# The last expert of a routed layer: another engine adds the stored rows, and the ending goes bank by bank

## The diff under test

GpSimd's multiplications and additions go. VectorE does each of the eight pieces in one operation, two in each of chunks 2 to 5 of the last expert: one after the chunk's second conversion, one after its sixth. For this its loop over the chunks is written out. The last chunk's down products go bank by bank: all of MB0's, then all of MB1's. `y_hi`, `y_lo`, the scatter and the last additions follow in the order of banks, each with its own signal, and the filler matmuls ahead of the scatter (`keep_warm`) go.

The declarations are left out; `y_in` holds the places of the four row blocks, `nat[:, 0, :], nat[:, 1, :], sig[:, 1, :], nat[:, 0, :]`, as before.

```diff
--- before.py
+++ after.py
...
@@ -608,37 +606,18 @@
 
                     pool.wait_ge(y_landed, last_job * 16 + 64)
                     pool.sem_inc(waited, 1)
-                    y_in = (nat[:, 0, :], nat[:, 1, :], sig[:, 1, :], nat[:, 0, :])
 
                     def bring(n):
                         pool.dma_start(y_in[n], y_rows[n * P:(n + 1) * P, :]).then_inc(y_back, 16)
 
                     for n in range(3):
                         bring(n)
-                    pool.wait_ge(dve_step, base[("gates", 1, 0)][2] + STAGE_SHAPES["gates"][2])
-                    for i in range(8):
-                        n, c = divmod(i, 2)
-                        t = n % 2
-                        cs = slice(c * 512, (c + 1) * 512)
-                        if i == 0:
-                            pool.wait_ge(y_back, 48)
-                        if i == 2:
-                            pool.wait_ge(y_added, 2)
-                            bring(3)
-                        if i == 6:
-                            pool.wait_ge(y_back, 64)
-                        pool.wait_ge(unit_used, last_job * N_FFN + (MOE0 + Y_ADD + 3 * i))
-                        pool.sem_inc(waited, 1)
-                        part = y_in[n][:, cs]
-                        pool.tensor_scalar(part, part, weight[:, n // 2, t:t + 1], None, ALU.mult).then_inc(y_scaled, 1)
-                        pool.wait_ge(y_scaled, i + 1)
-                        if n > 1:
-                            pool.wait_ge(y_added, i - 3)
-                        pool.tensor_tensor(x[:, t, cs], x[:, t, cs], part, ALU.add).then_inc(y_added, 1)
+                    pool.wait_ge(y_added, 2)
+                    bring(3)
                     pool.wait_ge(gains_in, 32)
                     for c in range(2):
                         cs = slice(c * 512, (c + 1) * 512)
-                        pool.wait_ge(last_added, c + 1)
+                        pool.wait_ge(last_added, 2 * c + 1)
                         pool.tensor_tensor(nat[:, 0, cs], x[:, 0, cs], gain_row[:, cs], ALU.mult).then_inc(gained, 1)
 
 
@@ -1122,14 +1101,14 @@
             def scatter():
 
                 pe.wait_ge(pickT_made, 1)
-                pe.wait_ge(y_lo_made, 1)
-                for t in range(NT):
-                    for c in range(2):
+                for c in range(2):
+                    pe.wait_ge(y_lo_made, c + 1)
+                    cs = slice(c * 512, (c + 1) * 512)
+                    for t in range(NT):
                         bank = (MB[2 + c], PB[1 + 2 * c])[t]
-                        cs = slice(c * 512, (c + 1) * 512)
                         pe.matmul(bank[:, :], pickT[:, t * P:(t + 1) * P], y_hi[:, cs], start=True, stop=False)
-                        last = pe.matmul(bank[:, :], pickT[:, t * P:(t + 1) * P], y_lo[:, cs], start=False, stop=True)
-                last.then_inc(scattered, 1)
+                        pe.matmul(bank[:, :], pickT[:, t * P:(t + 1) * P], y_lo[:, cs], start=False, stop=True
+                                  ).then_inc(scattered, 1)
 
             pe.wait_ge(zeroed, 1)
             layer_body(0, 0)
@@ -1160,14 +1139,28 @@
                 ffn_loop(MOE0, job * NF, NF + job * NF, src, 1, lambda: pe.wait_ge(y_taken, job + 1), None if final else ids)
                 if final:
                     turn_back()
+                    down_by_bank(MOE0 + 40, job * NF, NF + job * NF + (NF - 1))
                 else:
                     turn_rows(job + 1)
-                down(MOE0 + 40, job * NF, NF + job * NF + (NF - 1), 1, True)
+                    down(MOE0 + 40, job * NF, NF + job * NF + (NF - 1), 1, True)
+
+            def down_by_bank(u, turns, c):
+
+                for cc in range(2):
+                    cs = slice(cc * 512, (cc + 1) * 512)
+                    for i in range(2):
+                        if cc == 0:
+                            pe.wait_ge(aT_lo_made, c * 2 + (i + 1))
+                            lo_ready(u + i, turns)
+                        hi, lo = (row_view(w[slot_of(u + i)]) for w in (w_hi, w_lo))
+                        for k in range(2):
+                            last = product(MB[cc][:, :], (aT_hi[:, 2 * i + k, 0:P], aT_lo[:, 2 * i + k, 0:P]),
+                                           (hi[:, k, cs], lo[:, k, cs]), False, i == 1 and k == 1)
+                    last.then_inc(y_done, 1)
 
             with pe.Fori(0, last_job) as job:
                 expert(job, False)
             expert(last_job, True)
-            keep_warm(PB[0], WARM_END)
             scatter()
 
 
@@ -1505,12 +1498,11 @@
             job = last_job
             act_e.wait_ge(r_e_made, job + 1)
             ffn_points(MOE0, job * NF, NF + job * NF, 1, take_back, True)
-            act_e.wait_ge(unit_used, last_job * N_FFN + (MOE0 + N_FFN))
             for c in range(2):
-                last = act_e.activation(y_hi[:, c * 512:(c + 1) * 512], MB[c][:, :], ACT.Copy)
-            last.then_inc(y_hi_made, 1)
+                act_e.wait_ge(y_done, c + 1)
+                act_e.activation(y_hi[:, c * 512:(c + 1) * 512], MB[c][:, :], ACT.Copy).then_inc(y_hi_made, 1)
             warm_root()
-            square(DEPTH, 2 * DEPTH, [(2 * t + c, (t, c)) for t in range(NT) for c in range(2)])
+            square(DEPTH, 2 * DEPTH, [(2 * c + t, (t, c)) for c in range(2) for t in range(NT)])
             take_root(("last_norm", DEPTH, 0), 2 * DEPTH)
             act_e.wait_ge(dve_step, base[("last_norm", DEPTH, 0)][2] + 3)
             for c in range(2):
@@ -1968,21 +1960,25 @@
                                 aT_hi[:, bs, ts])
                 last.then_inc(aT_lo_made, 2 if half is None else 1)
 
-            def chunk_points(u0, o, c, tiles, first=None, second=None):
+            def chunk_points(u0, o, c, tiles, first=None, second=None, add=None):
                 for i in range(4, 8):
                     convert(u0 + i + AHEAD, o)
                     if first and i == 4:
                         first()
+                    if add and i == 5:
+                        add(0)
                 take_act(u0 + 7, o, c, tiles)
                 convert(u0 + 8 + AHEAD, o)
                 if second:
                     second()
                 take_turned(c, 0, tiles)
                 convert(u0 + 9 + AHEAD, o)
+                if add:
+                    add(1)
                 dve.wait_ge(unit_used, o * RAW + (u0 + 10))
                 take_turned(c, 1, tiles)
 
-            def ffn_points(u0, turns, c0, tiles, second=None, third=None, late=None, final=False):
+            def ffn_points(u0, turns, c0, tiles, second=None, third=None, late=None, final=None):
 
                 ahead = lambda u, o: convert(u + AHEAD, o)
                 for i in range(4):
@@ -1996,8 +1992,12 @@
                 chunk_points(u0, turns, c0 + 1, tiles, first, second)
                 if third:
                     third()
-                with dve.Fori(2, NF) as j:
-                    chunk_points(u0, turns + (j - 1), c0 + j, tiles)
+                if final:
+                    for j in range(2, NF):
+                        chunk_points(u0, turns + (j - 1), c0 + j, tiles, add=(lambda n: final(2 * (j - 2) + n)) if j < 6 else None)
+                else:
+                    with dve.Fori(2, NF) as j:
+                        chunk_points(u0, turns + (j - 1), c0 + j, tiles)
                 if late:
                     late()
                 if final:
@@ -2088,18 +2088,26 @@
             def pick_rows():
                 one_hot(pick_back, last_job + 1).then_inc(back_picked, 1)
 
+            def add_rows(i):
+                n, c = divmod(i, 2)
+                t = n % 2
+                cs = slice(c * 512, (c + 1) * 512)
+                dve.wait_ge(y_back, 48 if n < 3 else 64)
+                if n > 1:
+                    dve.wait_ge(y_added, i - 3)
+                v.scalar_tensor_tensor(out=x[:, t, cs], in0=y_in[n][:, cs], scalar=weight[:, n // 2, t:t + 1],
+                                       in1=x[:, t, cs], op0=ALU.mult, op1=ALU.add).then_inc(y_added, 1)
+
             job = last_job
             dve.wait_ge(r_e_made, job + 1)
-            ffn_points(MOE0, job * NF, NF + job * NF, 1, pick_rows, None, None, True)
-            dve.wait_ge(y_hi_made, 1)
+            ffn_points(MOE0, job * NF, NF + job * NF, 1, pick_rows, None, None, add_rows)
             for c in range(2):
+                dve.wait_ge(y_hi_made, c + 1)
                 cs = slice(c * 512, (c + 1) * 512)
-                last = rest(y_lo[:, cs], MB[c][:, :], y_hi[:, cs])
-            last.then_inc(y_lo_made, 1)
-            dve.wait_ge(y_added, 8)
-            dve.wait_ge(scattered, 1)
+                rest(y_lo[:, cs], MB[c][:, :], y_hi[:, cs]).then_inc(y_lo_made, 1)
             for i in range(4):
-                t, c = divmod(i, 2)
+                c, t = divmod(i, 2)
+                dve.wait_ge(scattered, i + 1)
                 cs = slice(c * 512, (c + 1) * 512)
```

(8 more changed lines are left out.)

## The program it belongs to

```python
def moe_ffn(h, router, w_gate, w_up, w_down):
    logits = (h @ router).astype(jnp.float32)
    top_val, top_idx = lax.top_k(logits, TOP_K)            # 2 of 8 experts
    top_w = jax.nn.softmax(top_val, axis=-1)
    gate = jnp.einsum("bske,bsk->bse", jax.nn.one_hot(top_idx, N_EXPERTS, dtype=jnp.float32), top_w)
    out = jnp.zeros(h.shape, jnp.float32)
    for e in range(N_EXPERTS):
        out = out + gate[..., e:e + 1] * swiglu(h, w_gate[e], w_up[e], w_down[e]).astype(jnp.float32)
    return out.astype(h.dtype)

def reference(x, ...):                                     # x: 256 tokens x 1024, float32
    for layer in range(2):
        x = x + mixers(rmsnorm(x, norm_mix_g[layer]))      # four gated token mixers
        h = rmsnorm(x, norm_ffn_g[layer])
        x = x + (swiglu(h, ...) if layer == 0 else moe_ffn(h, ...))   # hidden width 3584
    return rmsnorm(x, final_norm_g)
```

## The kernel as it stood

| what | time |
| --- | --- |
| median of 3 runs (lowest, highest) | 1753.91 us (1750.47, 1754.81) |
| the profiled execution, its span | 1750.88 us, 1749.1 us |
| TensorE matmuls busy | 1727.0 us (99%) |
| VectorE busy | 1358.7 us (78%) |
| ScalarE busy | 1106.0 us (63%) |
| GpSimd busy | 134.8 us (8%) |
| TensorE's share of the chain that ended last | 92% |
| span without GpSimd additions, 1617 to 1629: TensorE busy | 12.00 of 12.00 us |
| span with them, 1663 to 1680: TensorE busy | 16.34 of 17.00 us |
| one GpSimd addition at 1701.75 (multiplication before it, at 1698.88) | 3.10 us (2.79 us) |

### One profiled run, no edit

One profiled execution on the slowest core, in us unless ns is written; L12 is line 12 of the kernel. 1 busy time (PEld: TensorE's weight loads), 2 busy tenths in 40 slices (PEclk: granted clock), 3 DMA queues, 4 the chain that ended last, 5 costly groups with the idle time before them and its releaser, 6 DMA issues.

```text
span 1749.1 us, 24821 instructions
## 1 busy us (share of the span) xinstructions
PE 1727.0 (99%) x8488; PEld 1413.9 (81%) x8488; DVE 1358.7 (78%) x1251; ACT 1106.0 (63%) x961; POOL 134.8 (8%) x100
## 2 busy tenths in 40 slices
PE   9999999999999999999999999999999999999997
PEld 8987778888899877788878888888888888788776
DVE  6768955444467688688888888888888888888996
ACT  5664454434345644577777777777777777777775
POOL 2001110000000011210000000000000000000251
PEclk9999999999999999999999999999999999999999
DMA  9554546555536444589999999999999999999993
GB/s 321 191 162 129 178 158 202 177 184 186 185 120 200 152 145 148 178 308 377 358 361 374 370 368 362 366 380 362 361 382 366 355 378 361 363 376 365 394 368 120
DMA packets 211488, 489.25 MB, mean 280 GB/s; under 512 B 8798, under 2 KB 13022, under 8 KB 211312
## 3 DMA queue, kind: packets, MB, share of 16 engines
q1 hardware_dynamic: 206864, 474.10, 76.4%
q0 software_dynamic: 4576, 14.49, 2.4%
HBM read 482.52 MB, written 7.86 MB: 280 GB/s over the span
## 4 chain that ended last, share of the span: by engine, by line
PE 92%; DVE 3%; issue 2%; ACT 1%; DVEq 0%; ACTq 0%
PE PB L652 22%; PE PB L654 21%; PE PB L653 21%; PE MB L652 7%; PE MB L654 7%; PE MB L653 7%; PE PB L1026 2%; DVE w_lo L1545 1%; PE MB L838 1%; PE MB L814 0%; PE MB L1091 0%; PE MB L745 0%; PE MB L747 0%; PE MB L746 0%; DVE big L1816 0%
## 5 line engine op out<-in xcount | busy, mean ns | idle before, releaser
L1545 DVE TENSOR_TENSOR w_lo<-raw,w_hi 128x2048 fp32r<-128x2048 f32 x452 | 1029.1, 2293 | 245.5 <-ACT w_hi L1181 241.3
L1181 ACT ACTIVATE w_hi<-raw 128x2048 fp32r<-128x2048 f32 x452 | 859.0, 1901 | 210.1 <-PE PB L654 190.6
L652 PE MATMUL PB<-w_hi,e_hi 128*128 128x512 f32 x896 | 356.3, 398 | 0.0
L653 PE MATMUL PB<-w_lo,e_hi 128*128 128x512 f32 x896 | 354.1, 395 | 0.0
L654 PE MATMUL PB<-w_hi,e_lo 128*128 128x512 f32 x896 | 354.1, 395 | 0.0
L652 PE MATMUL PB<-w_hi,hT_hi 128*128 128x512 f32 (+2 forms) x608 | 233.7, 384 | 1.2 <-DVE w_lo L1545 1.2
L654 PE MATMUL PB<-w_hi,hT_lo 128*128 128x512 f32 (+2 forms) x608 | 229.7, 378 | 0.0
L653 PE MATMUL PB<-w_lo,hT_hi 128*128 128x512 f32 (+2 forms) x608 | 229.4, 377 | 0.0
L652 PE MATMUL MB<-w_hi,aT_hi 128*128 128x512 f32 x560 | 226.5, 405 | 0.0
L654 PE MATMUL MB<-w_hi,aT_lo 128*128 128x512 f32 x560 | 221.0, 395 | 0.0
L653 PE MATMUL MB<-w_lo,aT_hi 128*128 128x512 f32 x560 | 220.9, 395 | 0.0
(11 more groups left out here) (317 smaller groups left out, 1560.9 us busy)
## 6 DMA issues: line engine op xcount, KB each, us to landing
raw<-in_moe_w_gate SPq DMA_DIRECT2D x112, 1024.0 KB, 7.3
raw<-in_moe_w_up SPq DMA_DIRECT2D x112, 1024.0 KB, 7.4
raw<-in_moe_w_down SPq DMA_DIRECT2D x112, 1024.0 KB, 7.3
raw<-in_w_in SPq DMA_DIRECT2D x50, 1024.0 KB, 5.2
raw<-in_ffn_w_gate SPq DMA_DIRECT2D x14, 1024.0 KB, 5.0
raw<-in_ffn_w_up SPq DMA_DIRECT2D x14, 1024.0 KB, 5.1
raw<-in_ffn_w_down SPq DMA_DIRECT2D x14, 1024.0 KB, 5.0
raw<-in_w_branch SPq DMA_DIRECT2D x8, 1024.0 KB, 4.9
```

What stands on the lines that cost most here:

```text
L652: pe.matmul(out, lhs[0], rhs[0], start=first, stop=False)
L653: pe.matmul(out, lhs[0], rhs[1], start=False, stop=False)
L1181: act_e.activation(w_hi[slot_of(u)][:, 0:n], raw[u % RAW][:, 0:n], ACT.Copy).then_inc(hi_made, 1)
L1545: v.tensor_tensor(w_lo[slot_of(u)][:, 0:n], raw[u % RAW][:, 0:n], w_hi[slot_of(u)][:, 0:n].bitcast(F32), ALU.subtract).then_inc(lo_made, 1)
```

## Forecast, written ahead of the run

TensorE was taken to bound the kernel, busy without a gap in the last expert except for its waits to turn the activations. Waits 2.6 plus ending 2.6 gave 5.2 us off 1753.91: 1748.7 us, range 1745.0 to 1752.0.

## On the chip

New time over old: 0.9965, so close to no change.

The changed kernel takes 1745.49 us (median of 7 runs, 1744.6 to 1747.58), the kernel before 1751.48 us (median of 7, 1749.91 to 1754.81) beside it. The ratio is 0.9965 with a 95% interval of 0.9956 to 0.9974: faster by 6.0 us, or 0.35%, between the medians.

The account below looks back on a forecast made before the run.

Parts of the forecast that it names:

- The direction: Whole kernel: faster; chances faster by over 0.3% 0.43, within 0.3% 0.54, slower by over 0.3% 0.03.
- The term for the waits: Last expert: TensorE's waits to turn the activations, 2.6 us in sum, should vanish once GpSimd's work goes.
- VectorE has room for the additions: Last expert's chunks: eight additions of about 0.70 us, 1.4 us in a chunk of some 17.4 us, bring no new wait.
- The ending's size: After the last product: VectorE's first addition, at 1738.98 before, comes about 2.6 us earlier, net of a new wait.
- its reason: Ending: splitting and scattering half of the output, and half of the first addition's wait, hide under the second bank's products.
- a new wait of 0.8 us: Ending: the first bank wants the second half of `aT_lo` some 0.8 us before it is there.
- The way to a slower kernel: Last expert: VectorE falls behind, TensorE waits 0.7 us for each of eight additions, ending gains nothing: 1756.9 us; slower 0.03.

## Review

### Why the prediction was right, and where a step of it was not

**The direction, and that the gain has two parts, held.** It was forecast that taking GpSimd's additions away and running the ending in two halves would each save 2.6 us, 5.2 us from 1753.91 us, so 1748.7 us. Measured were 1745.49 us, 6.0 us less than the 1751.48 us of the kernel before. Of the 3.2 us by which the forecast time was too long, 2.4 us lie in the time it started from, a median of three runs, and 0.8 us in the saving. With the additions moved alone the kernel took 1748.62 us, with the ending alone 1748.98 us, which is 2.4 and 2.0 us less than the 1751.01 us of the kernel before beside them. These differences carry intervals of some 3 us, so the sizes are read from the traces: the move of the additions shortens the last expert by 3.51 us, the ending is 2.63 us shorter, and each half has the same size without the other.

**The main cause of the larger part: GpSimd's work slowed VectorE, and TensorE waited.** Before, GpSimd's multiplications and additions ran beside VectorE's conversions, which took 2592 ns in the mean of that stretch in place of 2287. In four chunks the activations then came late. When the changed kernel was given GpSimd operations that no result depends on, the conversions took 2592 ns in the mean again, TensorE waited 3.0 us in four places, and the time rose by 4.1 us. This agrees with what the Trainium skill states in "SBUF — State Buffer", Who interferes with whom: a VectorE instruction with two inputs in SBUF contends with a GpSimd instruction that reads SBUF. The same page, in the section SBUF: two separate sides, calls this an exclusive lock: who starts first keeps it, the other stands still. The rows of an addition in the kernel before agree. The pair of conversions started at 1701.40; its second one, and GpSimd's addition beside the pair:

```profile
1703.61 3.39 DVE L1545 TENSOR_TENSOR w_lo<-raw,w_hi 128x2048 fp32r<-128x2048 f32 x1
```

```profile
1701.75 3.10 POOL L637 TENSOR_TENSOR x_sb<-x_sb,nat 128x512 f32<-128x512 f32 x1
```

The first conversion, begun ahead of the addition, went undisturbed (1701.40 to 1703.61). The addition is on record from 1701.75 but ended only at 1704.85, 1.24 us behind the first conversion; the second conversion took 3.39 us in place of 2.29, so it lost 1.1 us. That is about the part of the addition that falls behind a conversion, and not its 3.10 us. The multiplications do not fit a lock that is held for the whole time on record: one on record for 1.57 us cost the conversion that started 0.32 us behind it only 0.22 us. Here the measurement decides.

**The term for the waits was too small: 2.6 us were taken, 3.5 us came back.** The prediction took the idle time that the trace shows before TensorE turns (transposes) the activations, 0.66 us in each of four chunks, as the loss. The loss is 0.88 us a chunk: with the wait a chunk took 18.10 us (from one start of VectorE's `act` to the next, 1688.83 to 1706.93), without it 17.22 us (1687.00 to 1704.22 in the kernel after). Rows of TensorE around the turn show why, first in the kernel before:

```profile
1706.67 0.39 PE L654 MATMUL MB<-w_hi,aT_lo 128*128 128x512 f32 x1
1707.72 0.65 PE L1026 MATMUL PB<-table,act 128*128 128x128 f32 x4 [0.67 <-DVE act L1958]
1708.13 0.47 PE L652 MATMUL MB<-w_hi,aT_hi 128*128 128x512 f32 x1
```

and in the kernel after:

```profile
1722.29 0.39 PE L633 MATMUL MB<-w_hi,aT_lo 128*128 128x512 f32 x1
1722.52 0.60 PE L1005 MATMUL PB<-table,act 128*128 128x128 f32 x4
1722.87 0.47 PE L631 MATMUL MB<-w_hi,aT_hi 128*128 128x512 f32 x1
```

From the last product ahead of the turn to the first behind it pass 1.46 us with the wait (1706.67 to 1708.13) and 0.58 us without it (1722.29 to 1722.87). Idle time is counted from the modelled end of the last product, 0.39 us after its start; but without a wait the next instruction starts 0.23 us after it, within that time. The wait thus costs the 0.66 us, 0.16 us more, and 0.06 us in a longer turn. The Trainium skill, "Perfetto Trace Analysis", Per-engine timelines, says that the end of a TensorE instruction is an estimate of the profiler; these rows agree.

**That VectorE has room for the additions held.** They were put at 0.70 us each, with no new wait. They take 0.74 us, and the next operation starts 0.66 us after an addition's start. TensorE shows no wait in the chunks that have them. From one start of `act` to the next pass 17.22 us with two additions between them (1687.00 to 1704.22), with one (1704.22 to 1721.44), and in the expert ahead with none (1565.25 to 1582.47).

**The ending's size held, partly by luck, and its reason only in part.** The prediction counted half of the split, 0.55 and 0.65 us, against a new wait of 0.8 us. For 2.6 us to come out, the remaining 2.2 us (2.6 + 0.8 - 0.55 - 0.65) had to be half of the scatter and half of the wait ahead of VectorE's first addition. But these are one stretch: that wait, 2.35 us, is the scatter, and half of it is 1.2 us. Counted once, the terms give 1.6 us. What happened is that all of the scatter left the path, not half. Behind the last product the changed kernel saves 3.51 us (6.02 us before, 2.51 us after, to the first square): 0.48 us of ScalarE's split, 0.60 us of VectorE's, and 2.43 us of the scatter, because the first bank's scatter ran while the second bank was being split. Ahead of it the order by banks costs 0.88 us (from the last `aT_lo` to the last product 4.61 us in place of 3.73), 0.62 us of it on record as idle. The net is 2.63 us.

The reason given, that the first bank's work hides under the second bank's products, describes the split in this trace, but the gain does not need it. With the last down products put back side by side, and the later steps still in the order of banks, each with its own signal, the ending did not grow by 2 us; it shrank by a further 0.60 us. Of the 3.51 us behind the last product only 0.28 us come of the order of the products. What shortened the ending is that every later step goes by banks and has a signal of its own: before, each step of the split, the scatter and the addition waited until both halves of the step ahead were done. With a signal for each bank and the products side by side the first square came 2.79 us after the last product in place of 6.02, although both banks then end almost together.

**The way to a slower kernel did not occur.** It supposed that VectorE falls behind at some 95% of a chunk and that TensorE waits 0.7 us for each addition. VectorE is busy for 16.05 us of a chunk of 17.22 us with two additions, 93%, and with GpSimd idle there is no such wait. With GpSimd busy and VectorE's additions present, the four waits grew only from 2.6 to 3.0 us, and the time, 1749.56 us, still was not above that of before.

### What to carry to other kernels

An engine that is busy 5% to 8% of the span can still cost the one that bounds it: look at the durations of its neighbour's instructions where it works, and compare them with a stretch where it rests. A wait of TensorE can cost more than its idle time, as here; take the distance between starts with and without it. When a saving is added up from pieces of a path, check that no two pieces are the same stretch: an engine's wait and the work it waits for are one. At the end of a kernel, first give each half of every step its own signal; change the order of the products only if the operands that the new order wants sooner are there in time.

### What the runs showed that had not been expected

- A wait of TensorE of 0.66 us of idle time costs 0.88 us.
- VectorE's additional work cost TensorE nothing measurable as long as it went into gaps: eight additions of 0.74 us, 5.9 us in all, and a chunk with two of them lasts 17.22 us, as one with none in the expert ahead.
- GpSimd is slowed as well as VectorE, and a multiplication costs VectorE less than an addition. Beside the multiplication at 1707.27, on record for 1.57 us, a conversion that started 0.32 us behind it took 2.51 us in place of 2.29. With both engines adding, the conversion started 0.44 us behind the multiplication and took 2.39 us, so it lost 0.11 us. From these two rows I estimate that the multiplication held the conversion back for about 0.55 us from its own start (0.32 + 0.22 and 0.44 + 0.11), a third of its recorded time. The additions cost 1.1 us (at 1701.75) and 0.48 us (at 1708.92, beside a conversion of 2.77 us). Where it started beside a pair of conversions the multiplication is on record for 2.79 us, and for 3.72 us where VectorE's addition came in besides. GpSimd in the timeline, and the conversion beside the second multiplication, first before, then with both engines adding:

```profile
1698.88 2.79 POOL L633 TENSOR_SCALAR nat<-nat,weight 128x512 f32<-128x512 f32 x1 [5.73 <-PE PB L654]
...
1707.27 1.57 POOL L633 TENSOR_SCALAR nat<-nat,weight 128x512 f32<-128x512 f32 x1 [2.42 <-PE MB L654]
1707.59 2.51 DVE L1545 TENSOR_TENSOR w_lo<-raw,w_hi 128x2048 fp32r<-128x2048 f32 x1
...
1708.92 2.33 POOL L637 TENSOR_TENSOR x_sb<-x_sb,nat 128x512 f32<-128x512 f32 x1
```

```profile
1698.91 3.72 POOL L629 TENSOR_SCALAR silu_g<-silu_g,weight 128x512 f32<-128x512 f32 x1 [5.85 <-PE PB L648]
...
1707.34 1.57 POOL L629 TENSOR_SCALAR silu_g<-silu_g,weight 128x512 f32<-128x512 f32 x1 [2.30 <-PE MB L648]
1707.78 2.39 DVE L1552 TENSOR_TENSOR w_lo<-raw,w_hi 128x2048 fp32r<-128x2048 f32 x1
```

- The traces divide what the separate signals save. Times from the start of the last product, in the kernel before and in the changed one with its last products side by side: ScalarE's split starts at 0.43 and -0.27 us, VectorE's at 1.55 and 0.37, the scatter at 2.98 and 1.20, the first addition at 5.18 and 1.94, the first square at 6.02 and 2.79. So 0.70 us come of splitting the first bank ahead of the last product, 0.48 and 0.60 us of VectorE and TensorE starting on one half, and 1.46 us of the first addition waiting for two scatter matmuls in place of eight.
- The filler matmuls ahead of the scatter seem to have cost and given nothing. With them the scatter starts 0.14 us after the recorded end of the `y_lo` it waits for (1736.64 to 1736.78), without them, products side by side, also 0.14 us (1730.53 to 1730.67). The granted clock is 1.00, the 2.4 GHz level, through the scatter with them (1734 to 1740) and without them (1729 to 1733). No run took them away alone, so this stays a reading of the traces.
